# Four activation sums moved within a block of the up projection, the down products in another order, the last norm by halves of channels

## The chip, the cores and the metric

The kernel runs on one core of one Trainium2 chip. Its time is the device time of one launch in microseconds, the median of several runs. TensorE (PE) multiplies, PEld is its weight load, VectorE (DVE) and ScalarE (ACT) work elementwise and read PSUM, GpSimd (POOL) works elementwise on SBUF, and SyncE (SP) issues most transfers. The engines run their own instruction streams and wait for each other on semaphores only.

## The reference

One layer of a hybrid decoder for 1024 prompt tokens and 32 sample tokens, D = 1024 channels, d_ff = 2816, all in float32:

```
h = rmsnorm(x); z = h @ w_in                       # 4864 columns
pool branch, three dilated attention groups, sigmoid gates -> merged
x = x + rmsnorm(merged @ w_out)
up = rmsnorm(x) @ ffn_w_up                         # 2 * 2816 columns
c = causal depthwise conv of width 3 over up, plus bias
act = gelu(c[:, :2816]) * c[:, 2816:]
x = x + rmsnorm(act @ ffn_w_down)                  # the last norm
```

Outputs are x for prompt and samples, and the states (keys, values, pool rows, last two rows of up).

## The kernel before

Float32 products are made of three passes of the faster float32r kind: each operand is split into a rounded high part (ACT copies it) and the rest, a low part (DVE subtracts). PE then adds hi*hi, hi*lo and lo*hi in PSUM.

**Up projection.** It runs in 22 blocks f of 128 columns of each half (gelu half and plain half). Within a block the 2x2 block product is done in Winograd's form: seven half-size products instead of eight, of 24 matmuls of 264 columns each, in the order 1, 2, 6, 7, 4, 5, 3 on PE (`up` under the tensor engine, line 1435 is the matmul). The 20 blocks 1 to 20 are a loop, unrolled by four; block 21 stands behind it. DVE adds up the seven products from PSUM in the order `c11`, `with_p6`, `with_p7` (line 2540), `c21` (2545), `c22` (2562, then 2550 to 2552), and `c12` (2550 to 2552), which belongs to block f-1 and is issued at the start of the next block. Between them it makes the low parts of the next weights (`low_weights`, line 2466), and the convolution (`near`, line 2580, `far`, 2585) and the gated product (`gated_up`) of the block before. PE waits for `c21` before product 3, and for `c12` before product 2 of the next block, since they use the same PSUM banks.

The weights of a block need four sums, too. These are made by POOL, in `sums` (lines 1025, 1028, 1029, 1033): each has two inputs in SBUF, and they start when `gated_up` has released the store of the activations, which POOL issues (line 1075).

**Sums of activations.** The down projection is in Winograd's form, too, over pairs of blocks. It needs four sums of a pair's activations: `row_sums` on DVE (lines 2604, 2605, 2607, 2609), four subtractions or additions of 128x512 with both inputs in SBUF, the third waiting for the first and the fourth for the third. In the kernel before they are issued at the end of every second block (the even ones, ten in the loop), behind the last `low_weights`, and so ahead of the next block's `near` and `c12`. POOL stores the result (line 1087). The eleventh is behind the loop.

**Down projection.** Seven products n of 11 steps m each; a step s = 11 n + m loads a 128x512 part of the activations and of the weights (SP, `load_down`, six buffers), ACT makes the high part (`split_down`, line 1917), DVE the low part (`low_down`, line 2520), PE runs four token tiles t of three 512-column matmuls (`passes`, line 1504). Three of the products carry the sample tokens as well (`sample_passes`, line 1512). In the last product the last LATE = 4 steps are run tile by tile, so that tile 0 is complete first. DVE adds each product to the output tiles at step 3 of the product behind it (`evict`), the last one in the end.

In step 1 of product 0 PE waits for the fourth `low_down` before the samples' first matmuls. DVE issues the low part of the samples (`low_samples`, line 2525) just ahead of that `low_down`, behind `near` and `far` of the last block.

**Last norm.** For each of nine tiles: ACT squares 1024 channels and sums them, then takes the root (`final_norm`, lines 2001 and 2004); DVE multiplies by the gain (2732), takes the reciprocal (2734), scales and adds the residual in one instruction (2738) (`final_rows`); SP stores the tile. Tiles 4 to 7 become complete with product 6 alone (its left half, `u3`), so these four stand behind PE's last matmuls:

```
for t in range(4):
    evict(6, t)
    final_rows(5 + t)
```

Of the kernel before, what the change touches and what calls it, by code (L numbers as in the profile page):

```python
# [23 lines left out]
P = 128  # L24
# [73 lines left out]
def build(nc, io):  # L98
    ctx = ExitStack()
    with ctx:  # L100
# [239 lines left out]
        NWD, LATE = 6, 4  # L340
# [5 lines left out]
        def bank_of(n, t):  # L346
            return (2 + 4 * n + t) % 7

# [214 lines left out]
        s_evac, S_EVAC = t_hi_done, U0 + 8  # L563
# [14 lines left out]
        def _(sp):  # L578
# [291 lines left out]
            def store_y(i):  # L870
                n = DOWN_ORDER[i]
                sp.wait_ge(y_ready, i + 1)
                if n == 8:
                    sp.dma_start(ys, fsum[:, :]).then_inc(y_out[i % 3], 16)
                else:
                    sp.dma_start(yp[n * P:n * P + P], y_tile[n][:, :]).then_inc(y_out[i % 3], 16)
# [14 lines left out]
            for i in range(NTILE):  # L891
                store_y(i)

            for s in range(3):
                sp.wait_ge(y_out[s], 16 * 3)
# [202 lines left out]
        def _(pe):  # L1098
# [416 lines left out]
            for n in range(7):  # L1515
                for m in range(FM if n < 6 else FM - LATE):
# [13 lines left out]
                    if n == 0:  # L1530
                        if m == 1:
                            pe.wait_ge(wd_lo_done, 4)
                            pe.wait_ge(cnat_done, FC - 1)
                        if m == 2:
                            pe.wait_ge(cedge, FC)
                            turn_tails(FC - 1, 6)
                        if m:
                            sample_passes(s - 1, 0, m == 1, False).then_inc(wd_used, 1)
                        if m == FM - 1:
                            mm = sample_passes(s, 0, False, True)  # L1540
                            mm.then_inc(wd_used, 1)
                    elif n in (1, 4, 5):
                        if m == 0 and n < 5:
                            pe.wait_ge(s_evac, S_EVAC + (1 if n == 1 else 2))
                        mm = sample_passes(s, 1 if n in (1, 5) else 0, m == 0 and n < 5, m == FM - 1 and n != 4)
# [12 lines left out]
        def _(act):  # L1558
# [424 lines left out]
            up(FC - 1, (FC - 1) % 4, last=True)  # L1983
            conv_start(FC - 1, 0)
            split_down(2)
# [7 lines left out]
            def final_norm(i):  # L1993

                n = DOWN_ORDER[i]
                rows = tile_of(n)[1]
                if n == 8:
                    act.wait_ge(t_step, U0 + 10 + 8)
                else:
                    act.wait_ge(f_free, 4 * (5 + n // 4) + n % 4 + 1)  # L2000
                act.activation(fjunk[0:rows, :], fsum[:, :] if n == 8 else y_tile[n][:, :], ACT.Square,
                               accum_out=pss[0:rows, 1, n:n + 1]).then_inc(o_ss, 1)
                act.wait_ge(o_ss, 9 + i + 1)
                act.activation(prms[0:rows, 1, n:n + 1], pss[0:rows, 1, n:n + 1], ACT.Sqrt, bias=eps[0:rows, 0:1],
                               scale=1.0 / D).then_inc(o_rms, 1)
            for s in range(5, NDOWN):
                if s == FM - 1:
                    split_samples(1)
                split_down(s)
                if s in (NDOWN - 8, NDOWN - 7, NDOWN - 5):  # L2010
                    final_norm({NDOWN - 8: 0, NDOWN - 7: 1, NDOWN - 5: 2}[s])
            for i in range(3, NTILE):
                final_norm(i)
# [3 lines left out]
        def _(dve):  # L2017
# [504 lines left out]
            def low_samples(part):  # L2522
                parts = ((0, FM - 1, FM), (1, 0, FM)) if part else ((0, 0, FM - 1),)
                for x, a, b in parts:
                    dve.tensor_tensor(s_both[:, x, a:b, TS:2 * TS], s_stage[:, x, a:b, :], s_both[:, x, a:b, 0:TS].bitcast(F32), ALU.subtract)
# [85 lines left out]
            def up(f, r, first=False, last=False, pair=None):  # L2611
# [30 lines left out]
                with_p7(f)  # L2642
                if not last and not first:
# [9 lines left out]
                if pair and pair[1]:  # L2653
                    row_sums(pair[0])
# [23 lines left out]
            def evict(n, t):  # L2678
# [17 lines left out]
                elif n == 3:  # L2696
                    last = dve.tensor_tensor(u3, ps, v, ALU.add)
                elif n == 6:
                    last = dve.tensor_tensor(u3, u3, ps, ALU.subtract)
                else:  # L2700
                    if n == 4:
# [11 lines left out]
            def evict_samples(i):  # L2713

                dst = (s_left[:, :], fsum[:, 0:DQ], fsum[:, DQ:D])[i]
                dve.wait_ge(wd_used, (1, 2, 6)[i] * FM)
# [7 lines left out]
            def final_rows(i):  # L2724

                n = DOWN_ORDER[i]
                rows = tile_of(n)[1]
                y = fsum[:, :] if n == 8 else y_tile[n][:, :]
                dve.wait_ge(o_ss, 9 + i + 1)
                if i == 0:  # L2730
                    dve.wait_ge(gain_in, 64)
                dve.tensor_tensor(y, y, gfin[0:rows, :], ALU.mult).then_inc(f_step, 1)
                dve.wait_ge(o_rms, 9 + i + 1)
                dve.reciprocal(prstd[0:rows, 1, n:n + 1], prms[0:rows, 1, n:n + 1]).then_inc(f_step, 1)
                dve.wait_ge(f_step, 2 * i + 2)
                if n % 4 == 0:
                    dve.wait_ge(x_in[n // 4], 16 * (4 if n == 0 else 3))
                dve.scalar_tensor_tensor(y, y, prstd[0:rows, 1, n:n + 1], xnat[0:rows, n, :], ALU.mult, ALU.add).then_inc(y_ready, 1)
            for s in range(5, NDOWN):
# [4 lines left out]
                if s % FM == 3 and s > FM:  # L2744
                    n = s // FM - 1
                    for t in range(4):
                        evict(n, t)
                    if n in (0, 1, 5):
                        evict_samples(min(n, 2))
                if s in (NDOWN - 8, NDOWN - 7, NDOWN - 5):  # L2750
                    final_rows({NDOWN - 8: 0, NDOWN - 7: 1, NDOWN - 5: 2}[s])
            final_rows(3)
            final_rows(4)
            for t in range(4):
                evict(6, t)
                final_rows(5 + t)
# [22 lines left out]
```

## Time and profile before

| | |
|---|---|
| median of 3 runs | 1499.31 us (1499.15 to 1501.26) |
| profiled execution | 1500.1 us, its span 1498.4 us |
| PE busy | 1446.4 us, 97% of the span |
| DVE busy | 995.2 us, 66% |
| ACT busy | 579.3 us, 39% |
| POOL busy | 467.2 us, 31% |
| mean granted TensorE clock | 0.995 |

The span runs from the first to the last instruction of the profiled execution. The up projection ends at 1247 us of it, the down projection's matmuls run from there to 1484 us, and what is behind that is the last norm. In the rows below a timeline's line gives start, duration, engine, line, operation, output<-inputs, shapes, and in brackets how long the engine was idle before it and what released it.

### The profile page before, as it was taken

Reading aid. Unit: us, or ns where it says so; the run is one execution under the profiler, and the core shown is the slowest. Engines: PE = TensorE matmul, PEld = TensorE weight load, DVE = VectorE, ACT = ScalarE, POOL = GpSimd, SP = SyncE. Lnnn points to the kernel's source line nnn. Section 1 sums busy time; section 2 is a strip of 40 time slices with the busy share of each in tenths; the row PEclk is TensorE's granted clock in tenths of the full one; section 3 lists DMA queues with packets and bytes.
Section 4 is the critical chain, followed back from the end, with each engine's and each line's share of the span. In section 5 each row is a group of like instructions: output and inputs, shape, how many; then the busy total and the mean of one; then the engine's idle time right before and its main releaser. Section 6 shows DMA issues by size and latency. Waiting matters only on the chain.

```text
span 1498.4 us, 25340 instructions
## 1 busy us (share of the span) xinstructions
PE 1446.4 (97%) x9396; PEld 1338.6 (89%) x9396; DVE 995.2 (66%) x1566; ACT 579.3 (39%) x1040; POOL 467.2 (31%) x405
## 2 busy tenths in 40 slices
PE   7999999999999999999989999999999999999996
PEld 6889999999999999988869999999999997788774
DVE  6575475567676662266598778877877787455557
ACT  7234233233333341144354443534444344333343
POOL 1124234241477639114431442343244331000000
PEclk9999999999999999999999999999999999999998
DMA  7234356461354448526435776676673227775443
GB/s 270 62 110 135 121 170 202 145 191 41 103 150 130 128 167 301 186 98 211 158 121 163 238 239 220 215 236 215 205 243 109 97 99 240 267 238 184 156 153 130
DMA packets 159737, 256.58 MB, mean 171 GB/s; under 512 B 18100, under 2 KB 112050, under 8 KB 157344
## 3 DMA queue, kind: packets, MB, share of 16 engines
q1 hardware_dynamic: 145879, 209.74, 44.1%
q0 software_dynamic: 13488, 45.15, 7.8%
q8 instruction: 53, 0.87, 0.2%
q10 hardware_dynamic: 288, 0.59, 0.1%
q14 instruction: 29, 0.23, 0.0%
HBM read 202.23 MB, written 97.41 MB: 200 GB/s over the span
## 4 chain that ended last, share of the span: by engine, by line
PE 82%; DVE 10%; issue 3%; ACT 3%; DMA 1%; DVEq 0%; SPq 0%; ACTq 0%
PE PS L1435 23%; PE PS L1263 16%; PE PS L1504 12%; PE PS L1158 9%; PE PS L1391 6%; PE PS L1139 5%; PE PS L1215 2%; PE PS L1187 1%; PE PS L1512 1%; PE PS L1201 1%; DVE wr_lo L2466 1%; PE PS L1363 1%; PE PS L1120 1%; PE PS L1171 1%; DVE down_lo L2520 1%
## 5 line engine op out<-in xcount | busy, mean ns | idle before, releaser
L1435 PE MATMUL PS<-h_lo,wr_hi 128*128 128x264 f32 x1056 | 216.0, 284 | 0.0
L1435 PEld LDWEIGHTS PS<-h_lo,wr_hi 128*128 128x128 f32 x1056 | 164.4, 188 | 0.0
L1435 PE MATMUL PS<-h_hi,wr_hi 128*128 128x264 f32 x704 | 146.5, 288 | 17.3 <-DVE cext L2552 13.2
L1435 PE MATMUL PS<-t_hi,wr_hi 128*128 128x264 f32 x704 | 149.5, 290 | 3.2 <-issue 2.3
L2520 DVE TENSOR_TENSOR down_lo<-down_stage,down_hi 128x1024 fp32r<-128x1024 f32 x77 | 92.9, 1223 | 82.9 <-ACT down_hi L1917 82.5
L1435 PE MATMUL PS<-t_hi,wr_lo 128*128 128x264 f32 x704 | 145.4, 284 | 0.0
L1917 ACT ACTIVATE down_hi<-down_stage 128x1024 fp32r<-128x1024 f32 x77 | 81.0, 1058 | 122.7 <-PE PS L1512 74.0
L1435 PEld LDWEIGHTS PS<-h_hi,wr_hi 128*128 128x128 f32 x704 | 109.0, 189 | 21.5 <-issue 14.1
L1504 PE MATMUL PS<-down_hi 128*128 128x512 f32 x308 | 121.1, 393 | 0.0
L1504 PE MATMUL PS<-down_lo,down_hi 128*128 128x512 f32 x308 | 121.0, 393 | 0.0
L1504 PE MATMUL PS<-down_hi,down_lo 128*128 128x512 f32 x308 | 120.8, 392 | 0.0
L1435 PEld LDWEIGHTS PS<-t_hi,wr_hi 128*128 128x128 f32 x704 | 110.0, 189 | 4.1 <-issue 3.7
L1435 PEld LDWEIGHTS PS<-t_hi,wr_lo 128*128 128x128 f32 x704 | 109.9, 188 | 0.0
L2466 DVE TENSOR_TENSOR wr_lo<-tw_stage,wr_hi 128x512 fp32r<-128x512 f32 x66 | 57.8, 877 | 78.2 <-ACT wr_hi L1861 78.0
L2184 DVE TENSOR_TENSOR tw_lo<-tw_stage,tw_hi 128x1024 fp32r<-128x1024 f32 (+1 forms) x28 | 55.3, 1974 | 80.3 <-ACT tw_hi L1672 80.2
L1435 PE MATMUL PS<-h_hi,wr_lo 128*128 128x264 f32 x528 | 107.5, 285 | 0.0
L1263 PE MATMUL PS<-hT_hi,tw_hi 128*128 128x352 f32 x480 | 104.7, 326 | 0.2 <-DVE tw_lo L2184 0.2
L1263 PE MATMUL PS<-hT_hi,tw_lo 128*128 128x352 f32 x480 | 103.4, 323 | 0.0
L1263 PE MATMUL PS<-hT_lo,tw_hi 128*128 128x352 f32 x480 | 103.3, 323 | 0.0
L1075 POOL DMA_DIRECT2D acts<-cact x22 | 12.2, 555 | 280.1 <-DVE cact L2596 266.4
L1932 ACT ACTIVATE cacc<-cext,cols 128x1072 f32<-128x1072 f32 x44 | 56.6, 1287 | 84.5 <-DVE cext L2552 82.3
L1263 PEld LDWEIGHTS PS<-hT_hi,tw_hi 128*128 128x128 f32 x480 | 81.4, 189 | 1.9 <-DVE tw_lo L2184 0.5
(342 smaller groups left out, 3653.5 us busy)
## 6 DMA issues: line engine op xcount, KB each, us to landing
tw_stage<-in_ffn_w_up SPq DMA_DIRECT2D x88, 256.0 KB, 4.5
out_k_s<-in_cache_k_w SPq DMA_DIRECT2D x8, 2044.0 KB
out_v_s<-in_cache_v_w SPq DMA_DIRECT2D x8, 2044.0 KB
qb<-zs SPq DMA_DIRECT2D x24, 512.0 KB, 5.1
acts<-cact POOLq DMA_DIRECT2D x22, 528.0 KB, 9.8
w_pair<-in_ffn_w_down SPq DMA_DIRECT2D x22, 512.0 KB, 4.7
wsum<-w_pair POOLq DMA_DIRECT2D x22, 512.0 KB, 5.0
asum<-row_sum POOLq DMA_DIRECT2D x11, 1024.0 KB, 4.4
```

The lines of the kernel that those rows point to most:

```text
L1139: last = pe.matmul(PS[:, bank, 0:GW], tokens(x, 0, n, k), w[:, k, :], start=(k == 0 and i == 0), stop=(k == KC - 1 and i == 2))
L1158: last = pe.matmul(PS[:, bank, :], tokens(x, g, j - 1, k), w[:, k, :], start=(k == 0 and i == 0), stop=(k == KC - 1 and i == 2))
L1215: last = pe.matmul(PS[:, 7, h * DH:(h + 1) * DH], PTm[:, h, blk * P:(blk + 1) * P], vr[(n - 1 + blk) % 10][:, h * DH:(h + 1) * DH], start= ...
L1263: last = pe.matmul(PS[:, bank + b, 0:BW], w[s][:, k, :], x[:, k, b * BW:(b + 1) * BW], start=(k == 0 and j == 0), stop=(k == kc - 1 and j ...
L1391: last = pe.matmul(PS[0:rows, 2 * (i % 2) + b, :], x, w[:, k, b * 512:(b + 1) * 512], start=(k == 0 and j == 0), stop=(k == KC - 1 and j = ...
L1435: last = pe.matmul(PS[:, bank + b, 0:BH], w[slot][:, k, :], x[:, k, b * BH:(b + 1) * BH], start=(k == 0 and j == 0), stop=(k == HK - 1 and ...
L1504: mm = pe.matmul(PS[:, bank_of(n, t), :], x[:, 0, rows], w[:, 1, :], start=(m == 0 and j == 0), stop=(m == FM - 1 and j == 2))
L1917: act.activation(d_hi[s % NWD], d_stage[s % NWD], ACT.Copy).then_inc(wd_hi_done, 1)
L1932: act.activation(cacc[a][:, 2:CW_], cext[a][:, 2:CW_], ACT.Identity, scale=taps[2][:, bass.ds(f + a * FC, 1)], bias=cb[:, bass.ds(f + a * ...
L2184: dve.tensor_tensor(tw_lo[s][:, 0:kc, :], tw_stage[s][:, 0:kc, :], tw_hi[s][:, 0:kc, :].bitcast(F32), ALU.subtract).then_inc(tw_lo_done, 1)
L2466: dve.tensor_tensor(wr_lo[slot][:, :, :], src, wr_hi[slot][:, :, :].bitcast(F32), ALU.subtract).then_inc(w_lo, 1)
L2520: dve.tensor_tensor(d_lo[s % NWD], d_stage[s % NWD], d_hi[s % NWD].bitcast(F32), ALU.subtract).then_inc(wd_lo_done, 1)
```

## The change

- In the up projection `row_sums` moves from the end of the even blocks to the place behind `with_p7`, ahead of the `low_weights` that waits for the next block's weights.
- Behind the last block ACT issues the high part of step 2 before the convolution's start; DVE issues `low_samples` and the fourth `low_down` ahead of `near` and `far` of the gelu half. `low_samples` has a signal of its own, and PE waits for that instead of the fourth `low_down`.
- The down products come in another order (the old product 4 is the new 3, 5 is 4, 3 is 5). Samples go with 1, 3 and 4 (before 1, 4 and 5). `evict` makes two additions in products 2, 3 and 5 (before: in 4).
- LATE is 5.
- The last norm is done by halves of channels: the half that is complete early is squared and multiplied by the gain early (`square(n, False)`, `early_gain`), the other half late; the early sum enters the root as its bias. Five of the nine tiles are finished during product 5. The last tile is scaled and stored in two halves.
- SP stores the five early tiles between the loads of steps 69 to 73.

```diff
-        NWD, LATE = 6, 4
+        NWD, LATE = 6, 5
...
+        def early_half(n):
+            return 1 if 4 <= n < 8 else 0
...
-                                 (asum[m, :, 1, :], wsum[m, :, 1, DQ:D]), (asum[m, :, 2, :], wsum[m, :, 0, DQ:D]),
-                                 (asum[m, :, 0, :], wsum[m, :, 0, 0:DQ]), (asum[m, :, 3, :], w_dn[2 * m + 1][:, DQ:D]),
+                                 (asum[m, :, 1, :], wsum[m, :, 1, DQ:D]), (asum[m, :, 0, :], wsum[m, :, 0, 0:DQ]),
+                                 (asum[m, :, 3, :], w_dn[2 * m + 1][:, DQ:D]), (asum[m, :, 2, :], wsum[m, :, 0, DQ:D]),
...
                         if m == 1:
-                            pe.wait_ge(wd_lo_done, 4)
+                            pe.wait_ge(s_evac, S_EVAC)
...
-                    elif n in (1, 4, 5):
+                    elif n in (1, 3, 4):
...
             up(FC - 1, (FC - 1) % 4, last=True)
+            split_down(2)
             conv_start(FC - 1, 0)
-            split_down(2)
...
+            def square(n, late):
...
+                y = (fsum if n == 8 else y_tile[n])[:, half * DQ:(half + 1) * DQ]
+                act.activation(fjunk[0:rows, 0:DQ], y, ACT.Square, accum_out=pss[0:rows, kept, n:n + 1]).then_inc(o_ss, 1)
+                act.wait_ge(o_ss, at)
+                if late:
+                    act.activation(prms[0:rows, 1, n:n + 1], pss[0:rows, 1, n:n + 1], ACT.Sqrt, bias=prms[0:rows, 0, n:n + 1],
+                                   scale=1.0 / D).then_inc(o_rms, 1)
+                else:
+                    act.activation(prms[0:rows, 0, n:n + 1], pss[0:rows, 0, n:n + 1], ACT.Identity, bias=eps[0:rows, 0:1],
+                                   scale=1.0 / D).then_inc(o_rms, 1)
...
                 with_p7(f)
+                if pair and pair[1]:
+                    row_sums(pair[0])
                 if not last and not first:
                     low_weights(f * 7 + 7, (7 * r + 7) % 4, tw_stage[0][:, 0:HK, :])
                 c21(f)
...
                     low_weights(f * 7 + 9, (7 * r + 9) % 4, ws_sum[1][:, :, :])
-                if pair and pair[1]:
-                    row_sums(pair[0])
...
             far(FC - 1, 1)
+            dve.wait_ge(wd_hi_done, 4)
+            low_samples(0).then_inc(s_evac, 1)
+            low_down(3)
             near(FC - 1, 0)
-            dve.wait_ge(wd_hi_done, 4)
-            low_samples(0)
-            low_down(3)
             far(FC - 1, 0)
...
-                elif n == 3:
-                    last = dve.tensor_tensor(u3, ps, v, ALU.add)
+                elif n == 5:
+                    dve.tensor_tensor(u3, ps, u3, ALU.add)
+                    last = dve.tensor_tensor(c22, ps, c22, ALU.add)
...
+            evict(6, 0)
             final_rows(4)
-            for t in range(4):
-                evict(6, t)
-                final_rows(5 + t)
+            evict(6, 1)
+            final_rows(5)
+            evict(6, 2)
+            evict(6, 3)
+            final_rows(6)
+            final_rows(7)
```

## Rows read from the trace of the kernel before

**Rows 1.** PE's waits from 690 us on: total, times, longest.
```profile
PE PS L1435 <- DVE cext L2552: 13.2, 10, 1.5
PE PS L1435 <- DVE cext L2545: 3.9, 2, 3.2
PE PS L1512 <- DVE down_lo L2520: 3.0, 1, 3.0
```
**Rows 2.** Timeline of DVE in block 10, an even one.
```profile
1041.56 0.70 DVE L2540 TENSOR_TENSOR u<-PS,u 128x528 f32<-128x528 f32 x1
1045.47 0.69 DVE L2466 TENSOR_TENSOR wr_lo<-tw_stage,wr_hi 128x512 fp32r<-128x512 f32 x1 [3.21 <-ACT wr_hi L1861]
1046.08 0.70 DVE L2545 TENSOR_TENSOR cext<-PS,u 128x528 f32<-128x528 f32 x1
1046.69 1.17 DVE L2466 TENSOR_TENSOR wr_lo<-tw_stage,wr_hi 128x512 fp32r<-128x512 f32 x1
...
1049.75 0.68 DVE L2604 TENSOR_TENSOR row_sum<-cact,cact 128x512 f32<-128x512 f32 x1
```
**Rows 3.** Timeline of POOL in the same block.
```profile
1042.91 1.31 POOL L1025 TENSOR_TENSOR ws_sum<-tw_stage 128x512 f32<-128x512 f32 x1
...
1045.55 1.76 POOL L1029 TENSOR_TENSOR ws_sum<-tw_stage,tw_stage 128x512 f32<-128x512 f32 x1
1047.28 1.75 POOL L1033 TENSOR_TENSOR ws_sum<-tw_stage,ws_sum 128x512 f32<-128x512 f32 x1
```
**Rows 4.** Timeline of PE in the same block: product 3 begins, product 2 of block 11.
```profile
1047.18 0.40 PE L1435 MATMUL PS<-h_hi,wr_hi 128*128 128x264 f32 x2
...
1054.48 0.52 PE L1435 MATMUL PS<-h_hi,wr_hi 128*128 128x264 f32 x2 [1.30 <-DVE cext L2552]
```
**Rows 5.** Timeline of DVE in block 0, where POOL makes sums beside it.
```profile
780.79 1.77 DVE L2466 TENSOR_TENSOR wr_lo<-ws_sum,wr_hi 128x512 fp32r<-128x512 f32 x1
782.48 1.75 DVE L2466 TENSOR_TENSOR wr_lo<-tw_stage,wr_hi 128x512 fp32r<-128x512 f32 x1
```
**Rows 6.** Timeline of POOL in the same stretch.
```profile
779.89 2.12 POOL L1028 TENSOR_TENSOR ws_sum<-ws_sum,tw_stage 128x512 f32<-128x512 f32 x1
781.97 1.72 POOL L1029 TENSOR_TENSOR ws_sum<-tw_stage,tw_stage 128x512 f32<-128x512 f32 x1
```
**Rows 7.** Timeline of DVE in block 9, an odd one: start of `c22`, end of `c12`.
```profile
1026.69 0.69 DVE L2562 TENSOR_TENSOR u<-PS,u 128x528 f32<-128x528 f32 x1
...
1031.69 0.18 DVE L2552 TENSOR_TENSOR cext<-PS,u 128x32 f32<-128x32 f32 x1
```
**Rows 8.** Timeline of PE where the down projection begins.
```profile
1252.21 0.40 PE L1504 MATMUL PS<-down_hi,down_lo 128*128 128x512 f32 x1
1255.56 0.69 PE L1512 MATMUL PS<-down_hi,s_both 128*64 128x512 f32 x1 [2.95 <-DVE down_lo L2520]
```
**Rows 9.** Busy time by stretch: length, PE, PEld, DVE, ACT, POOL, granted clock, DMA share, GB/s.
```profile
786.00:790.00 4.00, 4.00 (x34) 4.00 (x35) 3.07 (x8) 2.05 (x2) 0.00 (x0) 1.00 0.52 149
1256.00:1260.00 4.00, 4.00 (x13) 3.18 (x12) 2.84 (x4) 2.04 (x2) 0.46 (x1) 0.64 0.41 131
```
**Rows 10.** Timelines of ACT and of DVE where the down projection begins.
```profile
1249.17 1.04 ACT L1917 ACTIVATE down_hi<-down_stage 128x1024 fp32r<-128x1024 f32 x1
...
1253.88 0.48 DVE L2525 TENSOR_TENSOR s_both<-s_stage,s_both 128x320 fp32r<-128x320 f32 x1
```
**Rows 11.** DVE's waits in the down projection (1290 to 1440 us): total, times, longest.
```profile
DVE down_lo L2520 <- ACT down_hi L1917: 66.1, 37, 5.0
```
**Rows 12.** Timelines of PE, ACT and DVE in the end.
```profile
1483.78 0.39 PE L1504 MATMUL PS<-down_hi,down_lo 128*128 128x512 f32 x1
...
1490.73 0.68 DVE L2699 TENSOR_TENSOR y_tile<-y_tile,PS 128x512 f32<-128x512 f32 x1
...
1491.45 1.06 ACT L2001 ACTIVATE fjunk<-y_tile 128x1024 f32<-128x1024 f32 x1 [2.96 <-DVE y_tile L2699]
...
1493.96 1.28 DVE L2738 SCALAR_TENSOR_TENSOR y_tile<-y_tile,prstd,xnat 128x1024 f32<-128x1024 f32 x1
```

More of the change, by code:

```diff
@@ L347, in bank_of, with square_at @@
             return (2 + 4 * n + t) % 7
+        def early_half(n):
+            return 1 if 4 <= n < 8 else 0
+        def square_at(n, late):
+            i = DOWN_ORDER.index(n)
+            return NTILE + 1 + (i if i < 5 else i + 5) + (0 if not late else 5 if i < 5 else 4)
         def pairs_in(m):
@@ L562, in build @@
         smp_in, SMP_IN = sv_in[2], 16 * NB + 32 * 2
-        s_evac, S_EVAC = t_hi_done, U0 + 8
+        s_evac, S_EVAC = t_hi_done, U0 + 9
         wq_in = ((tw_in[0], tw_in[1]), (sk_in[0], sk_in[1]))
@@ L874, in store_y @@
                     sp.dma_start(ys, fsum[:, :]).then_inc(y_out[i % 3], 16)
+                elif i == NTILE - 1:
+                    for h in range(2):
+                        sp.wait_ge(y_ready, NTILE + h)
+                        sp.dma_start(yp[n * P:n * P + P, h * DQ:(h + 1) * DQ], y_tile[n][:, h * DQ:(h + 1) * DQ]).then_inc(y_out[h + 1], 16)
                 else:
@@ L890, in _ @@
                     sp.dma_start(xnat[0:TS, 8, :], x2s[TP:T, :]).then_inc(x_in[2], 16)
-            for i in range(NTILE):
+                if s >= 6 * FM + 3 and s < 6 * FM + 8:
+                    store_y(s - 6 * FM - 3)
+            for i in range(5, NTILE):
                 store_y(i)
             for s in range(3):
-                sp.wait_ge(y_out[s], 16 * 3)
+                sp.wait_ge(y_out[s], 16 * (4 if s == 1 else 3))
             for s in range(3):
@@ L1991, in _ @@
             tails_out(FC - 1, 6)
-            def final_norm(i):
-                n = DOWN_ORDER[i]
-                rows = tile_of(n)[1]
+            def square(n, late):
+                rows, at, kept = tile_of(n)[1], square_at(n, late), 1 if late else 0
+                half = early_half(n) ^ kept
                 if n == 8:
-                    act.wait_ge(t_step, U0 + 10 + 8)
+                    act.wait_ge(t_step, U0 + 10 + (8 if late else 5))
                 else:
[L2000 to L2005, printed above, removed]
+                    act.wait_ge(f_free, 4 * ((6 if late else 5) if n >= 4 else (4 if late else 1)) + n % 4 + 1)
+                y = (fsum if n == 8 else y_tile[n])[:, half * DQ:(half + 1) * DQ]
[7 more added lines that the diff above has]
+                                   scale=1.0 / D).then_inc(o_rms, 1)
             for s in range(5, NDOWN):
@@ L2009, in _ @@
                 split_down(s)
[L2010 to L2013, printed above, removed]
+                n, m = divmod(s, FM)
+                if n in (3, 5) and 4 <= m < 9:
+                    square(DOWN_ORDER[m - 4], n == 5)
+                if n == 6 and 4 <= m < 8:
+                    square(DOWN_ORDER[m + 1], False)
+            for i in range(5, NTILE):
+                square(DOWN_ORDER[i], True)
         @block.vector
@@ L2524, in low_samples @@
                 for x, a, b in parts:
-                    dve.tensor_tensor(s_both[:, x, a:b, TS:2 * TS], s_stage[:, x, a:b, :], s_both[:, x, a:b, 0:TS].bitcast(F32), ALU.subtract)
+                    last = dve.tensor_tensor(s_both[:, x, a:b, TS:2 * TS], s_stage[:, x, a:b, :], s_both[:, x, a:b, 0:TS].bitcast(F32), ALU.subtract)
+                return last
             def c11(f):
@@ L2700, in evict @@
                 else:
-                    if n == 4:
+                    if n == 2:
+                        dve.tensor_tensor(u3, ps, v, ALU.add)
+                    if n == 3:
                         dve.tensor_tensor(c22, ps, u3, ALU.add)
@@ L2743, in _ @@
                 low_down(s)
-                if s % FM == 3 and s > FM:
-                    n = s // FM - 1
+                n, m = divmod(s, FM)
+                if m == 3 and n:
                     for t in range(4):
[L2747 to L2752, printed above, removed]
-            final_rows(4)
-            for t in range(4):
-                evict(6, t)
-                final_rows(5 + t)
+                        evict(n - 1, t)
+                    if n in (1, 2, 5):
+                        evict_samples(min(n - 1, 2))
+                if n == 3 and m >= 6:
+                    early_gain(DOWN_ORDER[m - 6])
+                if n == 5 and m >= 6:
+                    final_rows(DOWN_ORDER[m - 6])
+                if n == 6 and 6 <= m < 10:
+                    early_gain(DOWN_ORDER[m - 1])
+            evict(6, 0)
+            final_rows(4)
+            evict(6, 1)
[4 more added lines that the diff above has]
+            final_rows(7)
 _OUT = [("y_prompt", (1, TP, D)), ("y_sample", (NB, NT, D)), ("pool_p", (1, 1, HIST, PW)), ("pool_s", (1, NB, HIST, PW))]
```

35 lines of the change are left out of this document (23 added, 12 removed).

## The prediction, made before the changed kernel was run

> **What bounds the kernel now.** I read the page first: PE is busy for 97% of the span, so time can come only from the places where PE waits and from what stands behind its last matmul. PE's waits from 690 us on name the first two [rows 1]: ten waits of 1.3 us (13.2 in all) for `c12`, one in each even block, and one of 3.0 us for the fourth `low_down`, where the down projection begins. Then the three engines' timelines of one even block [rows 2 to 4], the transition [rows 8 to 10] and the end [rows 12]. PE's last matmul ends at 1483.78 + 0.39 = 1484.17; the span ends at 1498.4, so 14.2 us are tail. The change goes for all three places.
>
> **Part 1: the four sums in DVE's idle stretch.** In block 10 `with_p7` starts at 1041.56 and the next `low_weights` at 1045.47 after 3.21 us of idle time [rows 2]. The sums take 0.68 us each, each started 0.08 before the end of the one before, some 2.5 together: alone they fit. But the stretch is idle for DVE only. POOL makes its four weight sums from 1042.91 to 1047.28 + 1.75 = 1049.03 [rows 3], released by the same `gated_up`. In the old place, 1049.75, POOL has just finished.
>
> What do DVE and POOL do to each other when both read two inputs from SBUF? Block 0 shows it. POOL's sum at 781.97 takes 1.72 instead of 1.31: it ends 1.13 after DVE's instruction, which ends at 780.79 + 1.77 = 782.56. DVE's next was issued at 782.48, takes 1.75 instead of 0.69, and ends 0.54 behind that POOL sum (784.23 against 783.69). The first of the two DVE instructions had itself been held by the POOL sum that ended at 779.89 + 2.12 = 782.01 [rows 5, 6]. So they take turns, one instruction each, although DVE had its next one queued. The loop has the same: POOL's third sum ends 1.15 behind the `low_weights` it met (1047.31 against 1046.16), and the second `low_weights` 0.55 behind that sum (1047.86); `c21`, which reads PSUM and one SBUF input, keeps its 0.70 beside them [rows 2, 3]. A turn of both costs 1.15 + 0.55 = 1.70 us.
>
> The Trainium skill, "SBUF — State Buffer", section "SBUF: two separate sides", says that a DVE instruction with two SBUF inputs and a GpSimd instruction that reads SBUF share a port pair under an exclusive lock, held for the whole instruction by whichever starts first. The trace agrees. The page gives no order for two that are both queued; if whoever starts first went on to the end, the four sums would pass ahead of POOL, and that is rival B.
>
> Now the new order in block 10. Row sum 1 starts 0.61 after `with_p7` (the step from 1046.08 to 1046.69), at 1042.17, sum 2 at 1042.77, ending 1043.45. POOL's first sum arrives at 1042.91, waits for 1043.45, and from there four turns follow: POOL 1 and row sum 3, POOL 2 and row sum 4, POOL 3 and the first `low_weights`, POOL 4 and the second one. The latter ends at 1043.45 + 4 x 1.70 = 1050.25, before at 1047.86: 2.4 late. From the start of `c22` to the end of `c12` a block without row sums takes 1031.87 - 1026.69 = 5.18 [rows 7]; `c22` starts 0.07 before the second `low_weights` ends, so `c12` ends at 1050.18 + 5.18 = 1055.36, and PE, 0.13 behind it as before, begins product 2 at 1055.49. Before it was 1054.48 [rows 4]. **The block gets 1.0 us longer**, not 1.3 shorter. PE's wait also changes place: `c21` follows the first `low_weights` and ends at 1043.45 + 3 x 1.70 - 0.08 + 0.70 = 1049.17, so product 3, which began at 1047.18, waits 2.1 us; a small wait of 0.2 is left at product 2. Ten blocks: +10.0 us. From both sides: -14.5 if nothing met (13.2 and a restart of 0.1 each), +16 if rows 1 and 2 of the sums were held as well (0.6 more per block). I take +10, since each step has a row of the same pair of instructions. The odd blocks stay as they are.
>
> **Part 2: the transition.** PE's last matmul before its wait starts at 1252.21, the next at 1255.56 instead of at the usual step, 1252.44: 3.1 us. In the stretch behind it the granted clock is 0.64 [rows 8, 9], 13 matmuls in 4 us where steps of 0.23 make 17; it began before 1256, and over the whole of it I count eight steps of 0.43: 1.6 us more. Now PE waits for `low_samples`. Its chain: ACT's copy for step 2 no longer stands behind the convolution's start (it ran at 1249.17 and ended at 1250.21 [rows 10]; DVE's third `low_down` began right behind it), so that `low_down` starts some 1.2 earlier, behind `near`. `low_samples` also passes one `near` of 1.25: it ends at 1253.88 + 0.48 - 1.2 - 1.25 = 1251.9 [rows 10]. PE is there at 1252.44: no wait, and no slow stretch, since PE goes on without a pause. What is late next is step 5, whose low part stands behind the row sums and `near`/`far`: following the timelines, DVE has it at about 1262.85, and PE wants it at 1262.74. I charge 0.1: **-4.6 us**. Bounds: -4.7, and -1.2 if only the third `low_down`'s place were gained.
>
> **Part 3: the tail.** Per tile before: addition 0.68, square 1.06 and its read-out, gain 1.2, reciprocal, scaling 1.28, in turns over DVE and ACT, 4.4 us for each of four tiles [rows 12]; DVE had not begun tile 4's when PE was three quarters through. Now LATE = 5 parts the tiles by 5 x 0.68 = 3.4 us of PE, and a tile needs about 3.65 (addition 0.6, half square and read-out 0.9, half gain 0.6, reciprocal 0.2, scaling 1.3). So tiles 4 and 5 are done at PE's end. Behind the end: `evict(6, 3)` 0.7, tile 6's gain (0.6), reciprocal (0.2) and scaling (1.2), to 2.7; tile 7's half gain, reciprocal and two half scalings, to 4.7, its square and root on ACT lying beside tile 6. The half-width operations have no row here; I take 0.68, that of a 128x512 sum [rows 2], for each, between a half of the full one and all of it (+1.5 over the chain). Before, the span ended 1498.4 - (1493.96 + 1.28) = 3.2 us behind the last scaling; a half store should need about the same, 3.1. The tail is 7.8 instead of 14.2: **-6.4 us** (bounds -7.2 and -4.5).
>
> **What hides the rest.** Additions: two more per tile, 8 x 0.68 = 5.5 us of DVE, 9 early and late half steps on DVE and ACT, the stores between the loads. DVE waits 66.1 us for ACT in 150 us of the down projection [rows 11], ACT in turn for PE's buffers, and PE waits for nothing. Queued behind the longer `evict` are the `low_down` of steps 4 on, with four steps (11 us of PE) made ahead; in product 5, five `final_rows` of about 2.1 beside `low_down` 1.15 take 16.3 for 13.6 of PE, caught up in the four steps behind. Without that cover a product's end would cost up to 2.5 us. The new order of products itself moves no matmul. SP's loads stand behind 0.4 us of issue for each early store and are five steps ahead. I cost all at 0.
>
> **The sum.** +10.0 - 4.6 - 6.4 = -1.0 us, on the profiled execution 1500.1 - 1.0 = 1499.1. That execution is 0.8 above the median of 1499.31, so I predict 1498.3: no change that can be told.
>
> **The rivals.**
> A, the forecast: 62%, 1495.5 to 1500.5.
> B, POOL does not get its turn between the row sums, or not each time. If the four pass ahead of POOL, the second `low_weights` is some 0.3 late, `c12` is in time, and the block gains 1.2: -12 - 11 = -23, 1476; with one or two turns saved 1482 to 1494. For it: POOL comes when two sums have begun. Against it: every meeting in rows 5 and 6 alternates. 16%.
> C, slower: the clock falls at product 3. A wait of 1.5 us left it up [rows 1], one of 3.2 as well (1.00 behind 785.88), one of 2.95 brought it to half (0.64) [rows 1, 9]; PE had run without a pause before the latter, as it does in the loop. 2.1 lies between. The slow stretch cost 1.6 there; 0.2 of it would be covered at product 2, so 1.4 per block that has it: with four of ten 1504, with all 1512. It decides against the kernel from three blocks on. 12%.
> D, tail or cover falls short: PE waits at a product's end, or the half stores land late, at 3 to 5 us: 1501.5 to 1503.5. For it: product 5's overfull steps; against it: rows 11. 10%.
>
> What a measurement tells from no change is 0.2%, 3.0 us: below 1496.3 and above 1502.3. From A 0.08 lies below, from B 0.16; above: C 0.12, half of D 0.05, and 0.01 of A. So faster 0.24, same 0.58, slower 0.18. Range 1492 to 1505: it leaves out most of B, C's worse half, and little of D. The likeliest one's own range is 1495.5 to 1500.5.
>
> **What would show it.** Part 1: PE waits for `cext` of line `c21` ten times, about 2.1 us, and hardly for `c12`; row sums 3 and 4 and both `low_weights` take 1.2 to 1.8 us each, POOL's sums all about 1.7; a pair of blocks lasts 44.6 instead of 43.6. Part 2: no PE wait near 1252, clock 1.00 there. Part 3: the span ends 7.8 us behind PE's last matmul. Wrong it is if row sums stay at 0.68 (B), or if the granted clock leaves 1.00 within the loop (C).

## The result and the profile after

The changed kernel takes 1488.33 us (median of 4 runs, 1488.31 to 1488.64) against 1499.73 us before in the same comparison: a ratio of 0.9923, interval 0.9906 to 0.9940. Forecast was 1498.3, no change. The profiled execution spans 1486.6 us, 11.8 less than the 1498.4 of before.

PE's waits from 690 us on, after (what it waited for: total, times, longest):

```profile
PE PS L1448 <- DVE cext L2566: 12.3, 12, 3.2
```

The ten waits for `c12` and the transition's wait of [rows 1] are gone. In their place PE waits for `c21` at product 3, in ten even blocks, 0.9 us each. The other two of the twelve lie ahead of the first even block: the longest, 3.2, was there before the change as well, and one of 0.3. Block 10 after, DVE, then POOL (start, us, engine, line, operation):

```profile
1041.71 0.69 DVE L2561 TENSOR_TENSOR u<-PS,u 128x528 f32<-128x528 f32 x1
1042.33 0.68 DVE L2625 TENSOR_TENSOR row_sum<-cact,cact 128x512 f32<-128x512 f32 x1
1042.93 0.68 DVE L2626 TENSOR_TENSOR row_sum<-cact 128x512 f32<-128x512 f32 x1
1043.53 0.68 DVE L2628 TENSOR_TENSOR row_sum<-row_sum,cact 128x512 f32<-128x512 f32 x1
1044.24 1.67 DVE L2630 TENSOR_TENSOR row_sum<-cact,row_sum 128x512 f32<-128x512 f32 x1
1045.83 1.78 DVE L2486 TENSOR_TENSOR wr_lo<-tw_stage,wr_hi 128x512 fp32r<-128x512 f32 x1
1047.54 0.69 DVE L2566 TENSOR_TENSOR cext<-PS,u 128x528 f32<-128x528 f32 x1
1048.15 1.14 DVE L2486 TENSOR_TENSOR wr_lo<-tw_stage,wr_hi 128x512 fp32r<-128x512 f32 x1
...
1043.06 2.30 POOL L1038 TENSOR_TENSOR ws_sum<-tw_stage 128x512 f32<-128x512 f32 x1
1045.45 1.62 POOL L1041 TENSOR_TENSOR ws_sum<-ws_sum,tw_stage 128x512 f32<-128x512 f32 x1
```

Read the durations, not the starts: an instruction that is held shows as a long one. POOL's first sum is there at 1043.06, while the second row sum runs, but its 2.30 end at 1045.36, and of these the last 1.15 lie behind the third row sum. It waits until the third row sum has ended (1044.21). The fourth, which needs the third's result, is issued 0.03 behind that end, and now POOL is first; the fourth takes 1.67. From there the two alternate as forecast. One turn fewer than forecast is taken, and the second `low_weights` ends at 1049.29 instead of 1050.25. `c12` is in time.

The next two blocks compare PE's progress, first before and then after. Three points stand in both: the transpose of `ctail` ahead of the first even block's wait, the first matmul of the down projection, and the last transpose of `ctail`, in the transition. After also has PE's first matmul that needs the samples (1251.75) and PE's last one; before, the last one stands in [rows 12].

```profile
825.94 0.27 PE L1418 MATMUL PS<-ident,ctail 128*18 128x128 f32 x1
...
1246.85 0.39 PE L1504 MATMUL PS<-down_hi 128*128 128x512 f32 x1
...
1260.35 0.28 PE L1418 MATMUL PS<-ident,ctail 128*18 128x128 f32 x1
```

```profile
827.01 0.27 PE L1431 MATMUL PS<-ident,ctail 128*18 128x128 f32 x1
...
1246.16 0.39 PE L1517 MATMUL PS<-down_hi 128*128 128x512 f32 x1
...
1251.75 0.40 PE L1525 MATMUL PS<-down_hi,s_both 128*64 128x512 f32 x1
...
1254.98 0.27 PE L1431 MATMUL PS<-ident,ctail 128*18 128x128 f32 x1
...
1478.74 0.39 PE L1517 MATMUL PS<-down_hi,down_lo 128*128 128x512 f32 x1
```

So the kernel after is 1.07 us late at the first of these points, 0.69 ahead at the first matmul of the down projection (the loop: -1.76), 5.37 ahead at the last transpose (the transition: -4.68), and 5.04 ahead at PE's last matmul (the rest of the down projection gives 0.33 back). The tail is 1486.6 - 1479.13 = 7.47 us instead of 14.23: -6.76. Together 1.07 - 1.76 - 4.68 + 0.33 - 6.76 = -11.80.

The 1.07 is mostly the clock, not the change. Windows (length, busy time of the engines, granted clock, DMA share, GB/s), after; [rows 9] are those of before:

```profile
786.00:790.00 4.00, 4.00 (x22) 4.00 (x22) 3.07 (x8) 2.16 (x2) 0.00 (x0) 0.59 0.55 158
1256.00:1260.00 4.00, 4.00 (x20) 3.12 (x18) 3.86 (x6) 4.00 (x6) 1.63 (x3) 1.00 0.29 118
```

Behind the same wait of 3.2 us in block 0 the clock stayed at 1.00 before and fell to its lower level (1.2 GHz) for a while after. At the transition, where PE no longer waits, it is the other way round.

### The profile page after: what moved, and what is told of

It reads as the page before. It is cut to its first block, busy times and chain, and to the rows that moved or that the text cites. A ratio compares the mean times of both kernels' runs of the same rounds, so it can differ in the third digit from the quotient of the medians.

```text
span 1486.6 us, 25388 instructions
## 1 busy us (share of the span) xinstructions
PE 1448.3 (97%) x9396; PEld 1339.0 (90%) x9396; DVE 1018.5 (69%) x1584; ACT 583.9 (39%) x1067; POOL 478.9 (32%) x405
## 4 chain that ended last, share of the span: by engine, by line
PE 76%; DVE 12%; issue 6%; ACT 3%; DMA 1%; DVEq 0%; ACTq 0%; SPq 0%
PE PS L1448 17%; PE PS L1276 16%; PE PS L1517 13%; PE PS L1171 9%; PE PS L1404 5%; PE PS L1152 4%; DVE wr_lo L2486 2%; PE PS L1228 2%; PE PS L1200 1%; PE PS L1525 1%; PE PS L1214 1%; PE PS L1376 1%; PE PS L1133 1%; DVE cacc L2601 1%; DVE cact L2616 1%
## 5 line engine op out<-in xcount | busy, mean ns | idle before, releaser
L2486 DVE TENSOR_TENSOR wr_lo<-tw_stage,wr_hi 128x512 fp32r<-128x512 f32 x66 | 67.4, 1023 | 47.1 <-ACT wr_hi L1874 46.9
```

The lines of the kernel that those rows point to most:

```text
L2486: dve.tensor_tensor(wr_lo[slot][:, :, :], src, wr_hi[slot][:, :, :].bitcast(F32), ALU.subtract).then_inc(w_lo, 1)
```

## The experiments

The row sums are numbered in the changed kernel's order; the fourth reads the third's result.

**Part 1 alone.** Against before:

```
                 with_p7(f)
+                if pair and pair[1]:
+                    row_sums(pair[0])
...
                     low_weights(f * 7 + 9, (7 * r + 9) % 4, ws_sum[1][:, :, :])
-                if pair and pair[1]:
-                    row_sums(pair[0])
```

> The kernel before with part 1 alone: the four row sums of an even block stand behind with_p7, everything else as before. By the working of the prediction (POOL gets a turn behind each row sum, four turns of 1.70 us follow) a block gets 1.0 us longer: about 1509.7 us, PE waits about 2.1 us at product 3. By the trace of the changed kernel (row sum 3 passes ahead of POOL, three turns follow) the loop gains 0.6 to 1 us in all: about 1499.0 us, with ten waits of 0.9 us at product 3 in the place of ten of 1.3 us at product 2. The transition's wait of about 3 us and a tail of 14.2 us stay.

1498.8 us, 0.9991 (0.9982 to 1.0001) of before: part 1 brings 2.7 us at most (the interval's end), and not +10. Its waits and one window:

```profile
PE PS L1435 <- DVE cext L2545: 11.7, 12, 2.5
PE PS L1512 <- DVE down_lo L2520: 2.9, 1, 2.9
```

```profile
1256.00:1260.00 4.00, 4.00 (x20) 3.13 (x19) 2.83 (x5) 3.33 (x5) 0.65 (x2) 1.00 0.42 130
```

The second shows what the prediction could not know: behind the same wait at the transition the clock stays up here. The slow stretch of [rows 9] is no fixed price of that wait.

**Part 1 undone.** The diff is the reverse, in the changed kernel.

> The changed kernel with part 1 undone: the row sums stand behind the last low_weights again, parts 2 and 3 stay. Two theories on the 11.4 us. If parts 2 and 3 bring all of it and part 1 next to nothing: about 1489 us (0.6 us above the changed kernel's 1488.3), with ten waits of 1.3 us at product 2, no wait at the transition and a tail of about 7.4 us. If the row sums' move has a share of the gain of its own that the places of the PE waits hide (the ten waits of 1.3 us at product 2 were 13.2 us): 1492 us or more.

1489.21 us, 0.9922 (0.9905 to 0.9938), against 0.9923 with part 1: parts 2 and 3 bring nearly all of it. A pair of blocks lasts 43.58 us on average here and 43.43 in the changed kernel, so that part 1 is worth about 1.5 us in ten pairs; the intervals of the medians are too wide to show that.

```profile
PE PS L1448 <- DVE cext L2573: 13.3, 10, 1.5
```

**Later sums.** The aim was POOL's arrival one row sum earlier, to tell turns with a memory (M) from "an instruction that was not held hands on to the next" (H).

```
-                with_p7(f)
+                with_p7(f, twice=bool(pair and pair[1]))
```

> The changed kernel with one more DVE instruction of 0.62 us ahead of with_p7 in the even blocks: with_p7's own addition a second time, written to unused room. The row sums start 0.62 later, so that POOL's first sum arrives while row sum 1 runs instead of row sum 2. Theory M (memory: at a meeting goes first who did not go first at the last meeting; POOL ended the last one): row sum 2 passes at 0.68, then POOL goes, row sum 3 takes about 1.7, row sum 4 about 1.7: four turns, PE's wait at product 3 grows from 0.9 to about 2.6 us, about 1505 us. Theory H (a DVE instruction that was not held itself hands on to DVE's next one, if that is ready at its end; POOL gets in where DVE's next one is not ready or the one before was held): row sums 2 and 3 pass at 0.68, POOL goes before row sum 4, which waits for row sum 3: PE's wait grows by about 0.6 to 1.5 us, about 1494 us.

1530.76 us: both missed. Two blocks show why:

```profile
874.97 0.68 DVE L2627 TENSOR_TENSOR row_sum<-cact,cact 128x512 f32<-128x512 f32 x1
875.57 0.68 DVE L2628 TENSOR_TENSOR row_sum<-cact 128x512 f32<-128x512 f32 x1
876.17 0.68 DVE L2630 TENSOR_TENSOR row_sum<-row_sum,cact 128x512 f32<-128x512 f32 x1
876.89 1.67 DVE L2632 TENSOR_TENSOR row_sum<-cact,row_sum 128x512 f32<-128x512 f32 x1
...
875.42 2.59 POOL L1038 TENSOR_TENSOR ws_sum<-tw_stage 128x512 f32<-128x512 f32 x1
...
1063.95 1.98 DVE L2627 TENSOR_TENSOR row_sum<-cact,cact 128x512 f32<-128x512 f32 x1
1065.86 1.78 DVE L2628 TENSOR_TENSOR row_sum<-cact 128x512 f32<-128x512 f32 x1
1067.56 1.77 DVE L2630 TENSOR_TENSOR row_sum<-row_sum,cact 128x512 f32<-128x512 f32 x1
1069.36 1.63 DVE L2632 TENSOR_TENSOR row_sum<-cact,row_sum 128x512 f32<-128x512 f32 x1
...
1064.08 1.30 POOL L1038 TENSOR_TENSOR ws_sum<-tw_stage 128x512 f32<-128x512 f32 x1
```

In the block at 875 (and one other) POOL came during the first row sum, the second and third passed, and the fourth was held: against M. In the eight others POOL came 0.12 to 0.13 us behind the first one's issue and won at once (1.30, its undisturbed time), although DVE had worked without a gap there too; the instruction before, `with_p7`, reads PSUM. Then all four were held, each by one POOL sum. PE waited 3.9 us in each of these eight blocks, and the granted clock fell as well:

```profile
1072.00:1076.00 4.00, 3.65 (x18) 3.66 (x19) 2.95 (x8) 1.58 (x2) 0.23 (x1) 0.57 0.89 325
```

**A fourth sum that waits for nothing.**

```
-                dve.wait_ge(row_step, i * 4 + (ROW_STEP + 3))
-                dve.tensor_tensor(row_sum[:, 3, :], a12, row_sum[:, 1, :], ALU.subtract)
+                dve.tensor_tensor(row_sum[:, 3, :], a12, row_sum[:, 0, :], ALU.subtract)
```

> The changed kernel with the fourth row sum reading row sum 0 (long done) in the place of row sum 1 and without its wait for the third; that leaves the fourth sum's right value out. Theory M (turns with a memory): POOL still goes between row sums 3 and 4, the fourth takes about 1.7 us, PE waits 0.9 us at product 3 ten times, 1488.3 us as the changed kernel. Theory H (POOL gets in only where DVE's next one is not ready at the end of the one before, or that one was held): all four row sums take 0.68 us and follow at steps of 0.60, POOL's first sum starts behind the fourth, the wait at product 3 is gone: about 1480 us.

1478.57 us, 0.9867 (0.9843 to 0.9891). M is out: POOL waits 2.90 - 1.15 = 1.75 us while two row sums begin ahead of it.

```profile
1038.23 0.69 DVE L2628 TENSOR_TENSOR row_sum<-row_sum,cact 128x512 f32<-128x512 f32 x1
1038.84 0.69 DVE L2629 TENSOR_TENSOR row_sum<-cact,row_sum 128x512 f32<-128x512 f32 x1
...
1037.77 2.90 POOL L1038 TENSOR_TENSOR ws_sum<-tw_stage 128x512 f32<-128x512 f32 x1
```

**The order 1, 3, 2, 4.** The sum that reads the first now stands right behind it.

> The changed kernel with the second and third row sums exchanged (the one that reads row sum 0 now comes second), all values as the reference wants them. Row sum 3 is then long done when the fourth is issued; in its stead the second must wait for the first. Theory H (POOL gets in only where DVE's next instruction is not ready at the end of the one before, or the one before was held itself): the gap now lies behind the first sum, at about 0.02 us before POOL arrives. If DVE is first by that margin, all four take 0.68, PE's wait at product 3 is gone, about 1478 us. If POOL is first, the second sum is held and after it every one of the next three: waits of 3 to 4 us at product 3 in the blocks where that happens, 1505 to 1530 us. A rival in which only the number of sums between POOL's arrival and the end counts gives 1488 us as now.

1527.99 us, the bad branch in nine of the ten blocks: the second sum's issue (DVE) stands at 1064.20, POOL's at 1064.22, and POOL is first.

```profile
1064.20 1.89 DVE L2627 TENSOR_TENSOR row_sum<-row_sum,cact 128x512 f32<-128x512 f32 x1
...
1064.22 1.31 POOL L1038 TENSOR_TENSOR ws_sum<-tw_stage 128x512 f32<-128x512 f32 x1
```

In the remaining one POOL came later, during the second sum, and PE's wait at product 3 was 2.06 us, about what the prediction had forecast for every even block. Over the 4 us behind it the granted clock was 0.67:

```profile
881.08 0.51 PE L1448 MATMUL PS<-h_hi,wr_hi 128*128 128x264 f32 x2 [2.06 <-DVE cext L2566]
...
881.00:885.00 4.00, 3.92 (x22) 3.93 (x23) 2.96 (x6) 1.39 (x2) 2.05 (x4) 0.67 0.68 242
```

**The same order, ahead of `with_p7`.**

```
+                if pair and pair[1]:
+                    row_sums(pair[0])
                 with_p7(f)
-                if pair and pair[1]:
-                    row_sums(pair[0])
```

> As the kernel with the second and third sums exchanged, and the four sums stand ahead of with_p7 instead of behind it. Theory H: the gap behind the first sum closes 0.5 us before POOL comes, POOL arrives while the second runs, the third and fourth are ready and pass at 0.68; POOL's first sum starts behind the fourth. with_p7, 2.5 us later, delays nothing, since its result is wanted by c21 alone, behind low_weights. No wait at product 3 or product 2: about 1478 us. Rival: with_p7's lateness shows, PE waits for it through c21 as long as now (0.9 us) or longer: 1488 us or more.

1497.77 us, with waits of 1.7 to 1.9 us at product 3, and H falls: POOL comes during an undisturbed instruction whose successor is ready, and still the successor is held.

```profile
1045.68 0.69 DVE L2627 TENSOR_TENSOR row_sum<-row_sum,cact 128x512 f32<-128x512 f32 x1
1046.29 1.78 DVE L2628 TENSOR_TENSOR row_sum<-cact 128x512 f32<-128x512 f32 x1
...
1046.11 1.41 POOL L1038 TENSOR_TENSOR ws_sum<-tw_stage 128x512 f32<-128x512 f32 x1
```

The instruction at 1045.68 had waited for the one before it and stood behind a gap. From that came rule R.

**POOL waits for the row sums.** The changed kernel with, ahead of `sums(f + 2)` of an even block:

```
+                    if x:
+                        pool.wait_ge(row_step, i * 4 + (ROW_STEP + 4))
```

> The changed kernel, where POOL starts its four weight sums of an even block only when the four row sums are done (one more wait on POOL; row sums in the changed kernel's order). Theory H, and the account that a turn given to POOL ahead of the fourth row sum is all that is left of PE's wait: the four sums take 0.68 each, POOL's first sum starts some 0.1 behind the fourth, PE's wait at product 3 is below 0.2 us: about 1479 us. Rival (POOL's sums are the longer chain, so that their later start comes out at the products that read them): a wait of 0.5 to 1 us per block at another product, 1484 to 1489 us.

1483.43 us, 0.9891 (0.9874 to 0.9907): between the two times expected. The four sums are undisturbed, but POOL begins 0.34 us behind them, and the first `low_weights` runs into that; 0.4 us of wait per block are left at product 3.

```profile
PE PS L1450 <- DVE cext L2568: 7.3, 12, 3.2
```

**The signal alone undone** (transition).

```
-                            pe.wait_ge(s_evac, S_EVAC)
+                            pe.wait_ge(wd_lo_done, 4)
```

> The changed kernel where PE, at the beginning of the down projection, waits for the fourth low_down again instead of the signal of low_samples; the new order of DVE's and ACT's instructions there stays. By the trace of the changed kernel that low_down ends at 1252.36, PE wants it at 1251.75: a wait of about 0.7 us, 1489.0 us (so 2.4 of the 3.0 us came from the order, 0.6 from the signal). If the signal were what brought the gain: a wait of 2 us or more, 1490.5 us or more.

1488.53 us: the wait is 0.5 us, the ratio (0.9924) that of the changed kernel. The new order of DVE's and ACT's work made the gain, not the signal.

```profile
PE PS L1525 <- DVE down_lo L2540: 0.5, 1, 0.5
```

**Sums 3 and 4 in halves.**

```
+                for h in range(2):
...
+                    dve.tensor_tensor(row_sum[:, 1, c], row_sum[:, 0, c], a11[:, c], ALU.subtract).then_inc(row_step, 1)
+                for h in range(2):
...
+                    dve.wait_ge(row_step, i * 4 + (ROW_STEP + 2 + h))
+                    last = dve.tensor_tensor(row_sum[:, 3, c], a12[:, c], row_sum[:, 1, c], ALU.subtract)
```

> The changed kernel with the third and fourth row sums each made in two halves of 256 columns, so that each half of the fourth waits for a half of the third that is done by then; all values as the reference wants them, no wait in the row sums comes late. Rule R, formed from the runs so far (a POOL instruction that arrives while a DVE instruction runs gets its turn behind it only where that one itself stood behind a gap in DVE's work or was held by POOL; where it followed its predecessor without a gap, DVE goes on until its next gap): POOL arrives during row sum 2, which follows row sum 1 without a gap, so everything up to the end of the fourth passes; PE's wait at product 3 is gone or below 0.2 us, about 1479 us. Theory M (turns that alternate from the last meeting on): POOL gets in between the halves, each of them held, 1495 us or more. That the fourth sum passed in the earlier run only because it read another operand: POOL ahead of its first half as now, 1489 us.

1479.11 us, 0.9859 (0.9842 to 0.9875) of before: the best kernel here that computes what the reference does, some 9 to 10 us below the changed kernel (0.9923 - 0.9859 = 0.0064 of 1500 us is 9.6). No wait for `c21` is left in the even blocks.

```profile
1038.34 0.69 DVE L2626 TENSOR_TENSOR row_sum<-cact 128x512 f32<-128x512 f32 x1
1038.95 0.76 DVE L2631 TENSOR_TENSOR row_sum<-row_sum,cact 128x256 f32<-128x256 f32 x2
1039.62 0.76 DVE L2635 TENSOR_TENSOR row_sum<-cact,row_sum 128x256 f32<-128x256 f32 x2
...
1038.49 3.04 POOL L1038 TENSOR_TENSOR ws_sum<-tw_stage 128x512 f32<-128x512 f32 x1
```

**A small instruction between sums 3 and 4.**

```
+                dve.tensor_tensor(room[:, 0:64], a12[:, 0:64], a11[:, 0:64], ALU.subtract)
```

> The changed kernel with a subtraction of 64 columns, written to unused room, between the third and the fourth row sum; the fourth still waits for the third, which is done by the time the small one ends. Rule R: there is no gap any more, the fourth passes at 0.68, POOL's first sum starts behind it, PE's wait at product 3 is gone or below 0.2 us: about 1479 us, although there is more to do. If what lets POOL in is the number of DVE instructions that it has waited through, it gets in ahead of the fourth at the latest, and the time is 1489 us or more.

1489.35 us; rule R misses. There is no gap any more, and the fourth sum is held all the same. But it is issued at 1043.95, 0.04 behind the third's end (1043.91), so its wait for the third was only just met: the run does not tell the small instruction from that wait.

```profile
1043.22 0.69 DVE L2628 TENSOR_TENSOR row_sum<-row_sum,cact 128x512 f32<-128x512 f32 x1
1043.82 0.23 DVE L2629 TENSOR_TENSOR row_sum_room<-cact,cact 128x64 f32<-128x64 f32 x1
1043.95 1.79 DVE L2631 TENSOR_TENSOR row_sum<-cact,row_sum 128x512 f32<-128x512 f32 x1
```

**The halves ahead of `with_p7`** (the edit of the earlier run with the sums ahead of it).

> The kernel with the halved third and fourth sums, and the four sums ahead of with_p7. It differs from the earlier run with the sums ahead of with_p7 in that there is no gap behind the first sum. In that run POOL arrived during the second instruction, which stood behind a gap, and got its turn behind it although DVE's third was ready. Rule R: POOL arrives during the second one again, which now follows the first without a gap, all pass, no wait at product 3: about 1479 us. If the place ahead of with_p7 is what let POOL in there: waits of about 1.7 us at product 3 again, 1497 us.

1531.78 us: rule R misses again. In most blocks POOL came in the last 0.14 us of the second sum, too late to tell; the next three runs were made to settle that. All have the halves.

**A reader of SBUF in `with_p7`'s place**: a subtraction of 528 columns that nothing uses, then the sums, then `with_p7`.

> The kernel with the halved sums, where an instruction of with_p7's size that reads two inputs from SBUF and writes to unused room stands in with_p7's place, and with_p7 behind the row sums. DVE's run without a gap is as long as before, POOL arrives during row sum 2 as before, but no instruction that reads PSUM stands in the run. Rule R (a gap right behind which the DVE instruction stands, alone decides) and rule R2a (the gapless run must have lasted for some time): the sums pass, about 1479 to 1481 us. Rule R2b (a PSUM reader must stand in the run): POOL gets in, waits of 2 us and more at product 3, 1500 us or more.

**A gap and a small instruction ahead of `with_p7`.**

```
+                    dve.wait_ge(act_ready, pair[0] * 2 + 2)
+                    dve.tensor_tensor(room[:, 0:64], cact[0][:, 0:64], cact[1][:, 0:64], ALU.subtract)
                 with_p7(f)
```

> The kernel with the halved sums, where DVE waits ahead of with_p7 for its own last product of cact (a gap of about 0.12 us), and then makes a subtraction of 64 columns to unused room (0.14), with_p7 and the sums without a further gap. POOL arrives during row sum 1, some 0.28 us before its end. The run is about 1.1 us old then, and with_p7 stands in it. Rules R and R2b: the sums pass, about 1480 us. Rule R2a: POOL gets in behind row sum 1, 1500 us or more.

**The same, `with_p7` behind the sums.**

> As the kernel before it in this list, with with_p7 behind the row sums: a gap of 0.12 us, the small subtraction, then row sums 1 and 2, during which POOL arrives some 0.28 us before the end of row sum 2. Rule R (row sum 2 follows without a gap, and POOL comes early enough this time to be waiting): the sums pass, about 1480 us, and the earlier run with the sums ahead of with_p7 failed only because POOL came in the last 0.15 us of row sum 2. Rules R2a and R2b: POOL gets in behind row sum 2, 1500 us or more.

1479.18, 1531.01 and 1532.32 us: as R2a has it, three times. (R2a: the run without a gap must have lasted for some time.) In the last one DVE's third instruction is held although the second stood behind no gap and POOL came 0.18 us before its end:

```profile
1063.89 0.23 DVE L2671 TENSOR_TENSOR row_sum_room<-cact,cact 128x64 f32<-128x64 f32 x1
1064.03 0.68 DVE L2625 TENSOR_TENSOR row_sum<-cact,cact 128x512 f32<-128x512 f32 x1
1064.63 0.68 DVE L2626 TENSOR_TENSOR row_sum<-cact 128x512 f32<-128x512 f32 x1
1065.23 1.50 DVE L2631 TENSOR_TENSOR row_sum<-row_sum,cact 128x256 f32<-128x256 f32 x1
...
1065.13 1.33 POOL L1038 TENSOR_TENSOR ws_sum<-tw_stage 128x512 f32<-128x512 f32 x1
```

What is shown: POOL is passed by where it came during a row sum and DVE had worked without a gap and without a small instruction since its two products `cact` (1.2 and 0.2 us) (the changed kernel, the fourth sum free, the halves, the SBUF reader, two blocks of the later sums). It got its turn where the instruction ahead had been held, where a gap of 0.03 us or more lay in between, or a gap or a late wait together with a 64-column instruction. The other eight blocks of the later sums fit neither case: no gap, and POOL was first.

What decides stays open (the time since the gap, the number of instructions, how far ahead the next one is ready): the trace shows when an instruction is issued, not when it asks for SBUF. The last two runs are also weaker evidence for R2a than their times suggest. In them POOL came 0.18 to 0.20 us before the end of a running row sum in eight of the ten even blocks, and later still in the other two. The latest arrival that was passed by is hardly earlier: 0.22, in the changed kernel's second even block (POOL's issue at 869.65, the sum's end at 869.87). That POOL goes first when it comes within the last 0.2 us, whatever lay before, would give the same two times, and no run separates the two. The run with the sums ahead of `with_p7` is free of this doubt: POOL came 0.26 before the end there, behind a gap, and got its turn.

## Why the prediction was wrong

**Part 1, the failed step.** "POOL 1 and row sum 3", the first of the four turns, does not take place: the third row sum keeps its 0.68 and POOL's first sum comes behind it, so that three turns of about 1.70 follow. The reason for the four was [rows 5, 6], where DVE does give way with its next instruction queued; but there the instruction before had been held by POOL itself. That condition stood in the prediction as a remark and was not taken as a condition. With the fourth turn `c12` would have been late as well: the second `low_weights` ends 0.96 us earlier than forecast, the wait at product 3 is 0.9 instead of 2.1, and none is left at product 2 instead of 0.2. A pair of blocks lasts 43.43 us on average, 43.59 before, and 42.50 in the run with the halves, which has neither wait. Measured against that run, a wait of 0.9 costs 0.93 and one of 1.3 had cost 1.09; why a wait of 1.3 costs less than its length stays open, and with it why the loop gains only 1.8 us where PE's waits in it fall by 4.4 (from 13.2 to 8.8).

The loop shrank by 1.8 us instead of growing by 10.0, an error of 11.8 us; all other terms together miss by 1.0, in the other direction, which is mostly the 1.07 of the clock in block 0. It is rival B's second branch ("one or two turns saved 1482 to 1494"), held at 16%; its first, all four ahead, is the run with the halves, 1479 where B gave 1476.

The Trainium skill, "SBUF — State Buffer", section "SBUF: two separate sides", has whoever starts first keep the shared pair for the whole instruction. The trace agrees for each single instruction (POOL ends 1.12 to 1.17 behind the DVE instruction that it waited for, in every run); that several of DVE's go by ahead of a waiting POOL is what these runs add.

**Part 2** came as forecast: -4.7 for -4.6. `low_samples` ends at 1250.74 + 0.48 = 1251.22 (forecast 1251.9), PE passes 1251.75 without a wait. But 1.6 of the -4.6 was the clock behind one wait in one execution, which another execution with that wait did not have; the 3.1 are the change's.

**Part 3** was right in kind and short by 0.4: tail 7.5 instead of 7.8, -6.8 for -6.4. The half-width steps, taken at 0.68, took 0.69 (the last tile's gain, at 1481.77) and 0.75 (its two scalings, from 1482.56).

**What was costed at nothing** took 0.3 us of the gain back between the transition and PE's last matmul. **Rival C**, the falling clock, did not come about with waits of 0.9 us, nor with 1.9 (the 1497.77 us run). It did behind the one wait of 2.06 us in the order 1, 3, 2, 4 (0.67), and in nearly all blocks with waits of 3.2 to 3.9 us. The sum's term of +10 had put the clock behind a wait of 2.1 at nothing; the one wait of about that length in the loop is against it. One wait proves no rule, but it suggests that with the four turns C would have been likelier than its 12%. **Rival D** did not occur.

## What to carry to other kernels

Where DVE and POOL share SBUF, a turn is not a price per instruction: whether POOL gets in depends on what DVE did just before, and 0.6 us of shift moved this kernel by 42 us (1488 to 1531). A rule of alternation read from one place of a trace holds only with that place's condition; look whether the instruction ahead had itself been held. And a wait of 0.03 us for the instruction just before, on the same engine, can be enough to lose the turn: break the dependence (halves) rather than add a wait on the other engine.

## What was not expected of the hardware

A DVE run passed a waiting POOL instruction for up to 1.9 us (of 3.04, 1.15 are its own). With a 64-column instruction of 0.23 us ahead of the fourth sum it did not, though that sum's wait was met late as well. And the granted clock fell behind a wait of 3.2 us in one execution (0.59) and not in another (1.00) at the same place, which accounts for most of the 1.07 us between them there.
